# Output projection by chunks of the weights, and three raw token weights loaded one stage earlier

### Which function is being tuned?

```python
def _layer(x, norm_g, w_in, w_out, q_norm_g, k_norm_g, sinks, conv_w, conv_b, gate_b, mlstm_norm_g):
    h = _rmsnorm(x, norm_g)
    proj = h @ w_in
    ...
    (qa, ka, va, za, qm, km, vm, im, fm, om, zm, qs, ks, vs, zs) = jnp.split(proj, idx, axis=-1)
    ...
    y_a = _merge(_swa_attention(q_a, k_a, v_a, sinks)) * jax.nn.silu(za)
    ...
    y_b = _merge(h_m).astype(x.dtype) * jax.nn.sigmoid(om) * jax.nn.silu(zm)
    ...
    y_c = _merge(o_c).astype(x.dtype) * jax.nn.silu(zs)
    y = jnp.concatenate([y_a.astype(x.dtype), y_b, y_c], axis=-1)
    return x + y @ w_out
```

### Which lines change?

In `project` the order of the loops is turned: six of the eight chunks of the weights are multiplied with all four tiles as they come, and the last two chunks tile by tile, with the sums added and stored behind each half tile. The chunks of `y` are split one by one in four ring places. The order of the chunks is 0, 1, 2, 6, 3, 4, 5, 7. In `project_own` items 3, 4 and 5 no longer pass through the two raw places: `project_view` loads them in its last group but one into the space that the gates (`za`, `zs`, `gate`) take later, and the ring holds only the other items.

```diff
 def project_view(...):
...
+                    if g == GROUPS - 2:
+                        sp.wait_ge(norm.h_ready, GROUPS - 1)
+                        for m, raw in enumerate(token_raw):
+                            sp.dma_start(raw, A["w_own"][TOKEN_BLOCK + 1 + m]).then_inc(token_in, 16)
                     sp.wait_ge(km_tok_kept, g + 1)
...
 def project_own(...):
...
+    TOKEN_RAW = (3, 4, 5)
     items = blocks[0:EARLY] + tokens + blocks[EARLY:]
+    ring_items = [i for i in range(1, len(items)) if i not in TOKEN_RAW]
...
-                    if i >= 3:
-                        sp.wait_ge(w_ready, i - 1)
-                    kind, m = items[i]
-                    sp.dma_start(w_raw[i % 2][:], ...).then_inc(w_in[i % 2], 16)
+                    if i in ring_items:
+                        r = ring_items.index(i)
+                        if r >= 2:
+                            sp.wait_ge(w_ready, ring_items[r - 2] + 1)
+                        kind, m = items[i]
+                        sp.dma_start(w_raw[r % 2][:], ...).then_inc(w_in[r % 2], 16)
...
                 def high_weight(i):
                     raw, hi, _ = weight(i)
-                    act.wait_ge(*((w_in[i % 2], 16 * ((i + 1) // 2)) if i else (first_in, 16)))
+                    if i in TOKEN_RAW:
+                        act.wait_ge(token_in, 16 * len(TOKEN_RAW))
...
 def project(...):
+    ORDER = (0, 1, 2, 6, 3, 4, 5, 7)
+    LAST, RING = 2, 4
+    STEPS = KC - LAST
...
             @block.scalar
             def _(act):
                 act.wait_ge(w_out_in, 16 * W_EARLY)
-                high_y(0)
-                for k in range(KC):
-                    if k >= W_EARLY:
-                        act.wait_ge(w_in[part_of(k)], 3 * 16)
-                    nc.scalar.activation(w_hi[:, k, :], w_raw[k], ACT.Copy).then_inc(w_hi_done, 1)
-                for j in range(1, OWN):
-                    high_y(j)
+                for i, k in enumerate(ORDER):
+                    if i >= RING:
+                        act.wait_ge(multiplied, i - RING + 1)
+                    nc.scalar.activation(y_hi[i % RING][:], y[:, k, :], ACT.Copy).then_inc(y_hi_done, 1)
+                    if i >= W_EARLY:
+                        act.wait_ge(w_in[part_of(i)], 3 * 16)
+                    nc.scalar.activation(w_hi[:, i, :], w_raw[i], ACT.Copy).then_inc(w_hi_done, 1)
...
             @block.tensor
             def _(pe):
...
-                pe.wait_ge(split, 1)
-                for k in range(KC):
-                    pe.wait_ge(w_done, k + 1)
-                    for half in range(HALVES):
-                        mm = products(0, half, k)
-                        if k == KC - 1:
-                            mm.then_inc(multiplied, 1)
-                for j in range(1, OWN):
-                    pe.wait_ge(split, j + 1)
-                    for half in range(HALVES):
-                        for k in range(KC):
-                            mm = products(j, half, k)
-                        mm.then_inc(multiplied, 1)
+                for i in range(STEPS):
+                    wait_split(i)
+                    for j in range(OWN):
+                        for half in range(HALVES):
+                            mm = products(i, j, half)
+                    mm.then_inc(multiplied, 1)
+                for i in range(STEPS, KC):
+                    wait_split(i)
+                for j in range(OWN):
+                    for half in range(HALVES):
+                        for i in range(STEPS, KC):
+                            mm = products(i, j, half)
+                        mm.then_inc(multiplied, 1)
```

More of the change, by code:

```diff
@@ L49 @@
 QKV = 640
+TOKEN_BLOCK = 16
 STEP_GROUPS = GROUPS - 2
@@ L189, in low, with project_view @@
         self.nc.vector.tensor_tensor(self.lo(g), self.x[g % len(self.x)], self.hi(g).bitcast(F32), ALU.subtract).then_inc(self.h_ready, 1)
-def project_view(nc, A, gate_raw, h_own, stored, space, first_in):
+def project_view(nc, A, gate_raw, h_own, stored, space, first_in, token_raw, token_in):
     with ExitStack() as ctx:
@@ L517, in _, with project_own @@
                 keep_turned(GROUPS - 1)
-def project_own(nc, A, own, gate_raw, cols, decay, rows, snap, token_weights, inputs, heads, stored, first_in):
+def project_own(nc, A, own, gate_raw, cols, decay, rows, snap, token_weights, inputs, heads, stored, first_in, token_raw, token_in):
     QS, QM, ZA, ZM, ZS, OM, TOKEN = "qs", "qm", "za", "zm", "zs", "om", "token"
@@ L615, in weight @@
             kind, m = items[i]
-            raw = w_raw[i % 2][:] if i else own["qk"][:].rearrange("p h d -> p (h d)")[:, 0:KC * P].rearrange("p (k c) -> p k c", c=P)
+            if i in TOKEN_RAW:
+                return token_raw[TOKEN_RAW.index(i)], wq_hi[:, :, m * P:(m + 1) * P], wq_lo[:, :, m * P:(m + 1) * P]
+            raw = w_raw[ring_items.index(i) % 2][:] if i else own["qk"][:].rearrange("p h d -> p (h d)")[:, 0:KC * P].rearrange("p (k c) -> p k c", c=P)
             if kind != TOKEN:
@@ L662, in _ @@
                             sp.dma_start(dst, A[src]).then_inc(rope_in, 16)
-                    if i >= 3:
-                        sp.wait_ge(w_ready, i - 1)
-                    kind, m = items[i]
-                    sp.dma_start(w_raw[i % 2][:], A["w_own"][len(blocks) + m if kind == TOKEN else blocks.index(items[i])]).then_inc(w_in[i % 2], 16)
+                    if i in ring_items:
[3 more added lines that the diff above has]
+                        kind, m = items[i]
+                        sp.dma_start(w_raw[r % 2][:], A["w_own"][TOKEN_BLOCK + m if kind == TOKEN else blocks.index(items[i])]).then_inc(w_in[r % 2], 16)
                     if i == 10:
@@ L687, in high_weight @@
                     raw, hi, _ = weight(i)
-                    act.wait_ge(*((w_in[i % 2], 16 * ((i + 1) // 2)) if i else (first_in, 16)))
+                    if i in TOKEN_RAW:
+                        act.wait_ge(token_in, 16 * len(TOKEN_RAW))
+                    elif i:
+                        r = ring_items.index(i)
+                        act.wait_ge(w_in[r % 2], 16 * (r // 2 + 1))
+                    else:
+                        act.wait_ge(first_in, 16)
                     if freed_by(i):
@@ L1655, in project @@
         w_hi, w_lo = (sb(n, [P, KC, D_MODEL], F32R) for n in ("w_hi", "w_lo"))
-        y_hi, y_lo = ([sb(f"{n}{b}", [P, KC, P], F32R) for b in range(2)] for n in ("y_hi", "y_lo"))
+        y_hi, y_lo = ([sb(f"{n}{b}", [P, OWN_TOKENS], F32R) for b in range(RING)] for n in ("y_hi", "y_lo"))
         x = [sb(f"x{j}", [P, D_MODEL]) for j in range(OWN)]
@@ L1661, in project @@
         w_in, x_in = [sem(f"w_in{b}") for b in range(2)], sem("x_in")
-        part_of = lambda k: (k - W_EARLY) // 3
+        part_of = lambda i: (i - W_EARLY) // 3
         qcols = lambda j: slice(j * P, (j + 1) * P)
@@ L1667, in _ @@
             def _(sp):
-                for k in range(W_EARLY, KC):
-                    sp.dma_start(w_raw[k], A["w_out"][:, k, :]).then_inc(w_in[part_of(k)], 16)
+                for i in range(W_EARLY, KC):
+                    sp.dma_start(w_raw[i], A["w_out"][:, ORDER[i], :]).then_inc(w_in[part_of(i)], 16)
                 for j in range(OWN):
@@ L1694, in _ @@
             @block.tensor
             def _(pe):
[L1696 to L1700, removed]
@@ L1701, in _, with products @@
-                pe.wait_ge(split, 1)
-                for k in range(KC):
-                    pe.wait_ge(w_done, k + 1)
-                    for half in range(HALVES):
-                        mm = products(0, half, k)
-                        if k == KC - 1:
-                            mm.then_inc(multiplied, 1)
-                for j in range(1, OWN):
-                    pe.wait_ge(split, j + 1)
-                    for half in range(HALVES):
-                        for k in range(KC):
-                            mm = products(j, half, k)
+                def products(i, j, half):
+                    c, b = slice(half * N, (half + 1) * N), i % RING
+                    nc.tensor.matmul(out_ps[:, j, half, :], y_hi[b][:, qcols(j)], w_hi[:, i, c], start=(i == 0), stop=False)
+                    nc.tensor.matmul(out_ps[:, j, half, :], y_hi[b][:, qcols(j)], w_lo[:, i, c], start=False, stop=False)
+                    return nc.tensor.matmul(out_ps[:, j, half, :], y_lo[b][:, qcols(j)], w_hi[:, i, c], start=False, stop=(i == KC - 1))
@@ new lines, in wait_split @@
+                def wait_split(i):
+                    pe.wait_ge(split, i + 1)
+                    pe.wait_ge(w_done, i + 1)
+                for i in range(STEPS):
[7 more added lines that the diff above has]
+                for j in range(OWN):
+                    for half in range(HALVES):
+                        for i in range(STEPS, KC):
+                            mm = products(i, j, half)
@@ L1716, in _ @@
             def _(dve):
[L1717 to L1721, removed]
                 def add(j, half):
```

(19 more changed lines are left out.)

### Where does the old version spend its time?

One profiled execution on the slowest core, in us unless ns is written; L12 is line 12 of the kernel. 1 busy time (PEld: TensorE's weight loads), 2 busy tenths in 40 slices (PEclk: granted clock), 3 DMA queues, 4 the chain that ended last, 5 costly groups with the idle time before them and its releaser, 6 DMA issues. The chain is left out here.

```text
span 917.0 us, 15069 instructions; the slowest of 8 cores (904.4 to 917.0 us)
## 1 busy us (share of the span) xinstructions
PE 857.3 (93%) x6318; PEld 788.5 (86%) x6318; DVE 543.8 (59%) x744; ACT 362.3 (40%) x526; POOL 54.8 (6%) x91
## 2 busy tenths in 40 slices
PE   4988999999999999999999779999997999899698
PEld 3888999999999999999999579898885777677486
DVE  3756865577556855576543551573334887888541
ACT  3533423433433433442431431423233674676420
POOL 1200000000000000000000000200000111000000
PEclk9999999999999999999999889999997999999889
DMA  6442345232642335233432641536636931410431
GB/s 198 128 116 70 98 133 147 85 106 88 173 127 89 93 116 172 78 105 104 138 110 72 160 113 44 156 128 210 234 133 143 240 114 36 96 56 1 134 137 51
DMA packets 68685, 108.53 MB, mean 118 GB/s; under 512 B 10309, under 2 KB 50250, under 8 KB 66698
## 3 DMA queue, kind: packets, MB, share of 16 engines
q1 hardware_dynamic: 68618, 107.57, 40.0%
HBM read 71.57 MB, written 32.57 MB: 114 GB/s over the span
## 5 line engine op out<-in xcount | busy, mean ns | idle before, releaser
L434 PE MATMUL a_chan_ps<-a_h_hi,a_wc_hi 128*128 128x256 f32 x640 | 186.9, 292 | 4.2 <-DVE a_h_lo L174 4.2
L435 PE MATMUL a_chan_ps<-a_h_lo,a_wc_hi 128*128 128x256 f32 x640 | 182.4, 285 | 0.0
L436 PE MATMUL a_chan_ps<-a_h_hi,a_wc_lo 128*128 128x256 f32 x640 | 182.3, 285 | 0.0
L448 PE MATMUL a_tok_ps<-a_wt_hi,a_h_hi 128*128 128x264 f32 (+1 forms) x512 | 158.9, 310 | 1.8 <-ACT a_tok L403 1.6
L450 PE MATMUL a_tok_ps<-a_wt_hi,a_h_lo 128*128 128x264 f32 (+1 forms) x512 | 158.2, 309 | 0.0
L449 PE MATMUL a_tok_ps<-a_wt_lo,a_h_hi 128*128 128x264 f32 (+1 forms) x512 | 158.1, 309 | 0.0
L434 PEld LDWEIGHTS a_chan_ps<-a_h_hi,a_wc_hi 128*128 128x128 f32 x640 | 124.0, 194 | 5.4 <-issue 4.9
L435 PEld LDWEIGHTS a_chan_ps<-a_h_lo,a_wc_hi 128*128 128x128 f32 x640 | 124.3, 194 | 0.4
L436 PEld LDWEIGHTS a_chan_ps<-a_h_hi,a_wc_lo 128*128 128x128 f32 x640 | 124.1, 194 | 0.0
L448 PEld LDWEIGHTS a_tok_ps<-a_wt_hi,a_h_hi 128*128 128x128 f32 x512 | 96.3, 188 | 2.6 <-ACT a_tok L403 1.8
L449 PEld LDWEIGHTS a_tok_ps<-a_wt_lo,a_h_hi 128*128 128x128 f32 x512 | 96.4, 188 | 0.0
(11 more groups left out here) (240 smaller groups left out, 1398.0 us busy)
## 6 DMA issues: line engine op xcount, KB each, us to landing
a_xt<-in_x_view SPq DMA_DIRECT2D x15, 1024.0 KB, 5.5
b_w_raw<-in_w_own SPq DMA_DIRECT2D x20, 512.0 KB, 5.1
i_keys<-ks SPq DMA_DIRECT2D x32, 256.0 KB, 5.1
tok<-a_tok SPq DMA_DIRECT2D x16, 388.0 KB, 3.6
km<-a_km_tok SPq DMA_DIRECT2D x16, 384.0 KB, 5.9
b_v<-tok SPq DMA_DIRECT2D x7, 776.0 KB, 8.3
b_km<-km SPq DMA_DIRECT2D x7, 768.0 KB, 6.5
ks<-a_ks_hi SPq DMA_DIRECT2D x16, 256.0 KB, 2.1
```

The costliest lines, as they stand in the source:

```text
L434: nc.tensor.matmul(out, wc_hi[:, i, k, :], hi[:, k, :], start=(k == 0), stop=False)
L435: nc.tensor.matmul(out, wc_hi[:, i, k, :], lo[:, k, :], start=False, stop=False)
L436: mm = nc.tensor.matmul(out, wc_lo[:, i, k, :], hi[:, k, :], start=False, stop=(k == KC - 1))
L448: nc.tensor.matmul(out, hi[:, k, t], wt_hi[half][:, k, :], start=(k == 0), stop=False)
```

### How fast was the old version?

| | us |
|---|---|
| time, median of 3 runs (lowest, highest) | 919.75 (917.83, 919.81) |
| the profiled execution: its own time | 919.01 |
| its span on core 3, the slowest | 917.0 |
| spans of the 8 cores | 904.4 to 917.0 |
| TensorE matmul busy | 857.3 (93%) |
| VectorE busy | 543.8 (59%) |
| ScalarE busy | 362.3 (40%) |

### What did the forecast say?

TensorE, busy for 93% of the span, was taken to bound the kernel. Gains of 6.3 us in the own projection and 5.8 us in the output projection, together 12.1 off 919.75, gave 907.7 us, range 903.5 to 912.5.

### Faster or slower?

Change in run time: -1.3%.

The changed kernel took 907.41 and 906.09 us in its undisturbed runs, against 917.83 to 920.34 us before: a ratio of 0.9869 (95% interval 0.9848 to 0.9889), which from 919.78 us is 907.7 us. Two more of its runs, at 925.14 and 1008.19 us, had one die at a lower granted clock, and on the chips of the experiments cores 0 to 3 had it throughout, so the experiments are read on cores 4 to 7.

A forecast was written before the change was run, and what follows sets the result against it.

The forecast's parts named there:

- The bound: Whole kernel: TensorE, busy for 93% of the span, limits it; only its standstills and low clock can pay.
- The pause ahead of the first token products: Start of the own projection: TensorE's 3.4 us wait for the low half of a token weight should go.
- The wait for the gates' chain on VectorE: Own projection, a little after the first wait: TensorE's 2.9 us wait should go with the same late loads.
- The clock in the own projection: Around the first wait of the own projection: granted clock 0.78; the missing pause gives back about 1 us more.
- The 1 us taken off for later waits: Own projection: 1 us of the gain is swallowed by waits further on, leaving 6.3 us.
- The output projection: Last stage: 3.38 us wait covered, 2.9 us of clock, 0.5 us from smaller first splits; 6.8 us, less 1 us.
- The term for the clock: Output projection, behind the wait: 14 products in 6 us instead of one every 0.228 us, 2.9 us lost.
- The stores: End of the kernel: eight output stores within about 11 us instead of spread over 40, costing 1 us.
- The extra loads in the view's last group: View's last group: 1.5 MB of loads fall where TensorE has all that it needs.
- the strongest way to the other side: Stores queue 8 us, loads delay the view's last stores and barrier 6 us: about 922 us; chance of over 0.3% slower 0.03.

### Why was the prediction right in its sum, and where its terms were wrong?

The kernel became 12.05 us faster (0.9869 of 919.78 us; interval 10.2 to 14.0 us). The main cause is that TensorE no longer stands still while weights are loaded and split, neither ahead of the first token products (4.4 us on the mean of the cores) nor between the early chunks of the output weights and the third (0.5 to 3.8 us by core), and no longer runs at half clock behind these pauses. Each part was measured alone, on the mean of cores 4 to 7: the waiting token weights took 8.6 us off, the reordered output projection 3.0 us, together 11.6.

The bound. The forecast that TensorE bounds the kernel, and that only its idle time and its low clock can be won, held: all that was won lies at these two places, in idle time and in products at the low clock (TensorE's busy time fell from 857.3 to 853.2 us), and the mixers' stage, which the change does not touch, stayed at 163 us (0.6 us longer).

The pause ahead of the first token products. Foreseen as 3.4 us; it went away entirely. The 3.4 us, read on core 3, were the shortest of the eight cores. The others had 3.9 to 5.1 us, and the mean is 4.4.

The wait for the gates' chain on VectorE. This step failed. It was to vanish with the same loads, for 2.9 us. On the core that was read it fell from 2.9 to 1.2 us, but on the mean of the cores it only went from 1.5 to 1.2 us. The chain comes 6.7 us sooner, and TensorE comes to it just as much sooner. The two run side by side, and both stand behind the same loads. With the chain alone moved forward the kernel before gained 0.4 us. With the token pause filled by products that add nothing to the output, TensorE waited 3.4 us for the chain, and the own projection took 176.7 us, no less than without them (175.9 and 177.6 in two profiles). With only two raw weights waiting the pause stayed away but the chain came 2.8 us later than with three, and by the sum of the parts 4.8 of the 8.6 us were lost. Three waiting weights serve both at once, and give more than the two halves together: 8.6 us, against 3.8 with the pause gone and the chain late (6.8 less the 3.0 of the output projection), and 0.4 with the chain early and the pause left.

The clock in the own projection. This term was sized too small: 1 us foreseen, from the 0.78 of core 3. In the 6 us from the first token product the granted clock had a mean of 0.63 over the cores before and is 1.00 after, which is 6 times 0.37, or 2.2 us by estimate. With the 1.0 us that the pause was longer on the mean, it made up for most of the chain: 4.4, 0.3 and 2.2 us are 6.9, where 7.3 was foreseen before 1 us was taken off. The 1 us taken off for later waits was nearly there: of 6.7 us won at the gates' row products 6.6 were left at the end of the stage, and the mixers gave back 0.6. That the earlier start caused this 0.6 is not shown: on core 3 alone the unchanged stage took 162.0 us before and 165.1 after.

The output projection. Foreseen as 6.8 us less 1 for the stores. The term for the clock is 0.1 too large by its own numbers: 14 products at 0.228 us are 3.2 of the 6 us, which leaves 2.8, not 2.9. On core 3, which was read, the stage went from 52.0 us and a gap of 5.4 ahead of it to 46.0 and 4.7, which is 6.7 us, as the sum had it. On the mean of the cores it is 4.0. Where the loads came in time (pauses under 1 us on cores 1 and 5) the clock never fell back, nor did it on cores 2 and 6 with 1.7 and 2.2 us, while it did on the four with 2.1 to 3.8 us: in the same stage of the kernel before, core 1 first, then core 3:

```profile
866.00:870.00 4.00, 3.27 (x15) 1.00 0.97 291
870.00:876.00 6.00, 6.00 (x29) 1.00 0.41 157
```
```profile
866.00:870.00 4.00, 0.62 (x4) 0.91 1.01 293
870.00:876.00 6.00, 6.00 (x14) 0.50 1.00 365
```

The metric is the slowest core, and core 3 was slowest in part because of this stage (52.0 us against 46.6 on the quickest). After, all eight cores need 45.5 to 46.0 us there, and their spans lie within 8.6 us instead of 12.6.

The stores. The 1 us for packing them did not appear: they land in 2.2 us instead of 2.0, and from the last product to the end it is 3.6 us instead of 3.5. The extra loads in the view's last group cost nothing either: the own projection starts at 512.3 us in both, on the mean. So the strongest way to the other side, 8 us in the stores and 6 in the barrier, has nothing in it.

The sum of 12.1 us was thus met, within its interval, by terms that made up for one another, and that it was met so closely is luck. On core 3, whose rows it was added up from, the span fell by 16.5 us (917.0 to 900.5): 1.8 from an earlier start of the own projection, 11.2 in it instead of the 6.3 foreseen, 6.7 in the output projection, less 3.1 that the mixers took longer. On the mean of the cores it fell by 10.0 us. The 12.05 us of the metric lie between the two because another core, core 6, is the slowest now.

The Trainium skill, in "TensorE: Matmul & The Clock Gate", section "HAM oscillation — how this bites in real kernels", describes short bursts of products between waits for loads, each followed by a start at the low clock, and advises a loop order that does all K-tiles of one M-tile before TensorE waits for a load. The order here is another one (all tiles of a chunk), to the same end, and the trace agrees: with 12 products ahead of the third chunk four cores fell back to the low clock, with 48 none did.

### What carries over to other kernels?

When a pause of TensorE and a second chain both wait for the same loads, price them together and look for what serves both: taken singly, each here mostly uncovered the other. Add to a pause on TensorE what the granted clock costs behind it, from rows of several cores, since the pauses at one place can be 0.5 us on one core and 3.8 on another, and it is the worst core that the metric takes. Where only some of a stage's operands are there at its start, choose the loop order that gives them the most products, here all tiles of two chunks instead of one tile.

### What did the runs show of the hardware that I had not expected?

- A wait of about 3 us often cost nearly double, and not always. With two raw weights waiting and a wait of 3.2 us on core 5, the stretch from the gates' row products to the last token product took 25.3 us on the mean of cores 4 to 7; with the wait filled by useless products it took 22.6 or 22.7 on three of them, while the awaited result came no sooner. Behind the same row products the kernel before had a granted clock of 0.93 to the last token product on the cores that had waited 3.7, 2.9 and 2.0 us, and 1.00 on those that had waited 1.8 and 1.4. But in the kernel of before with filled pauses, waits of 3.0, 3.2 and 3.6 us at that place were followed by 1.00, and one of 3.9 by 0.93. So the length of the wait alone does not settle what it costs.
- The clock also fell without a pause. In the changed kernel, behind 24 products of 16 columns each, TensorE stayed busy and its clock still went down for about 4 us, on six of the eight cores. The kernel before has the same products and fell there on four. There are three such groups of 24 in the stage, and it fell behind the second alone; the products of 128 columns that follow them are a cause as likely, and neither was tried. The stretch with these products and the one behind it, core 4:

```profile
572.30:575.00 2.70, 2.70 (x26) 0.98 0.08 15
575.00:580.00 5.00, 5.00 (x22) 0.67 0.02 3
```

- With the output projection alone changed, cores 6 and 7 had a granted clock of 0.81 for about 15 us of steady products, and cores 4 and 5 had 1.00. The Trainium skill, in "TensorE: Matmul & The Clock Gate", section "Seeing it yourself", tells of a current limit that takes a whole die to 13/16, or 0.8125, of the clock once three of its cores run dense products, and holds it while the load lasts. The size agrees with the 0.81 of this trace. That it takes the whole die and lasts as long as the load does not: two cores of the die kept 1.00, TensorE stayed just as dense behind it at 1.00, and all eight cores of the changed kernel ran the last 118 to 120 us of the own projection at 0.99 or 1.00. With two raw weights waiting all four of cores 4 to 7 had 0.81 for a while in this stage (47.7 us), and with the wait filled none of them, in the same code of the stage (45.5 us). What starts it here was not tried.
